# Final norm in pairs of token tiles, short and down chunks spaced out, halo columns by one copy per gate and value pair

### What does this kernel compute?

```python
def block(args):                       # forgetting attention, 128 queries at a time
    i, qi, ci = args
    s = einsum('bhtd,bshd->bhts', qi, k) * scale + ci[..., :, None] - c[:, :, None, :]
    s = where(kpos[None, :] <= qpos[:, None], s, -inf)
    return einsum('bhts,bshd->bthd', softmax(s), v)

def conv_ffn(h, w_up, w_conv, b_conv, w_down):
    a = h @ w_up                                        # D_FF = 2816, gate and value
    a = depthwise_causal_conv(a, w_conv, width=3) + b_conv
    g, val = split(a, 2, axis=-1)
    return (silu(g) * val) @ w_down

h = rms_norm(x, norm_mix_g)
x = x + concat([spatial_gating(h), forgetting_attention(h)], -1) @ w_out
x = x + conv_ffn(rms_norm(x, norm_ffn_g), w_up, w_conv, b_conv, w_down)
return rms_norm(x, norm_final_g)
```

### What was edited?

The down chunks of the segment before move from after up pairs 1, 3, 6, 8, 11, 13 to after 0, 3, 6, 9, 12, 15. The final norm of segments 0 to 5 is done in two halves: token tiles 0 and 1 after up pairs 7 and 8, tiles 2 and 3 after 17 and 18, each half with its own reciprocal square root. Output stores and the next load of x go in the same halves. The short chunks (transposes, the halo up projection AT) get a cost that is 1.5 higher in the dealing out, and TensorE counts it after their last instruction; 22 AT chunks become 11 with double width. The four AG tiles become one tensor with a stride of 520 columns, and one GpSimd copy writes the halo columns of a gate and a value tile; it waits for the taps of both tiles four chunks before.

```diff
-DN_MIX = {1: (1, 0), 3: (1, 1), 6: (2, 0), 8: (2, 1), 11: (3, 0), 13: (3, 1)}
-RS_AFTER = 15
+DN_MIX = {0: (1, 0), 3: (1, 1), 6: (2, 0), 9: (2, 1), 12: (3, 0), 15: (3, 1)}
+REST = 1.5
+OUT_AT = {9: 0, 10: 1, 19: 2, 20: 3}
+X_AT = {12: 0, 21: 1}
...
-        c += [(("T", 0, t, 0), 2.2) for t in range(4)] + [(("TH", 0, 0, 0), 1)]
+        c += [(("T", 0, t, 0), 2.2 + REST) for t in range(4)] + [(("TH", 0, 0, 0), 1)]
...
-                if i == 0:
-                    c.append((("AT", 0, j, 0), 2))
+                if i == 0 and j % 2 == 0:
+                    c.append((("AT", 0, j, 0), 4 + REST))
...
-        AG = [T("AG%d" % i, [128, SEG + 2], F32) for i in range(4)]
+        AGT = T("AG", [128, 4, SEG + 8], F32)
+        AG = [AGT[:, i, 0:SEG + 2] for i in range(4)]
...
-                    if 0 < i < NS - 1 and x == RS_AFTER and y == 0:
+                    if 0 < i < NS - 1 and x == 16 and y == 1:
                         final_sq(i - 1, 3)
...
-            def final_rs(i):
-                v.wait_ge(s_sqf, 4 * i + 4)
-                x = ST[:, 24 + 4 * (i % 2):28 + 4 * (i % 2)]
+            def final_rs(i, lo=0, hi=4):
+                v.wait_ge(s_sqf, 4 * i + hi)
+                x = ST[:, 24 + 4 * (i % 2) + lo:24 + 4 * (i % 2) + hi]
                 step(v.tensor_scalar(out=x, in0=x, scalar1=EPS * D, scalar2=None, op0=ALU.add))
-                rsqrt(x, ST[:, 32:36], ST[:, 49:53])
+                rsqrt(x, ST[:, 32 + lo:32 + hi], ST[:, 49 + lo:49 + hi])
...
-                        if 0 < i < NS - 1 and x == RS_AFTER:
-                            final_rs(i - 1)
-                            final(i - 1, 0)
-                            final(i - 1, 1)
-                        if 0 < i < NS - 1 and x == RS_AFTER + 1:
-                            final(i - 1, 2)
-                            final(i - 1, 3)
+                        if 0 < i < NS - 1 and x in (7, 17):
+                            final_rs(i - 1, x // 10 * 2, x // 10 * 2 + 2)
+                        if 0 < i < NS - 1 and x in (7, 8, 17, 18):
+                            final(i - 1, x // 10 * 2 + x % 10 - 7)
...
-                if i == 0:
-                    p.wait_ge(s_ahalo, x + 1)
-                if u >= 4:
-                    p.wait_ge(s_c0, u - 3)
-                if x < 2 and y == 0:
-                    p.wait_ge(s_lf, c + 1)
-                p.tensor_copy(out=AG[u % 4][:, 0:2], in_=AHALO[:, x, y, 2 * i:2 * i + 2]).then_inc(s_hal, 1)
+                if y == 0:
+                    if i == 0:
+                        p.wait_ge(s_ahalo, x // 2 + 1)
+                    if u >= 4:
+                        p.wait_ge(s_c0, u - 2)
+                    if x < 2:
+                        p.wait_ge(s_lf, c + 1)
+                    p.tensor_copy(out=AGT[:, u % 4:u % 4 + 2, 0:2], in_=AHALO[:, x, :, 2 * i:2 * i + 2]).then_inc(s_hal, 1)
...
                             if k == 7:
                                 r.then_inc(s_lf, 1)
-                            yield 0.275
+                            yield 0.275 + (REST if k == 7 else 0)
```

More of the change, by code:

```diff
@@ L128, in __init__ @@
         for n in range(2):
-            c.append((("OT", 0, n, 0), 2.2))
+            c.append((("OT", 0, n, 0), 2.2 + REST))
         for n in range(2):
@@ L143, in __init__ @@
                 if i + 2 < NS and j in OT_AFTER:
-                    c.append((("OT", i + 1, OT_AFTER.index(j), 0), 2.2))
+                    c.append((("OT", i + 1, OT_AFTER.index(j), 0), 2.2 + REST))
             if i + 1 < NS:
                 if i + 2 == NS:
-                    c += [(("OT", i + 1, n, 0), 2.2) for n in range(2)]
+                    c += [(("OT", i + 1, n, 0), 2.2 + REST) for n in range(2)]
                 for n in range(2):
@@ L152, in __init__ @@
             if i + 1 < NS:
-                c += [(("T", i + 1, t, 0), 2.2) for t in range(4)]
+                c += [(("T", i + 1, t, 0), 2.2 + REST) for t in range(4)]
         self.kinds = [k for k, _ in c]
@@ L335, in build_nc @@
         TH = MASKH[:, :].bitcast(F32)
-        ATR = [T("ATR%d" % i, [128, 2, NT], F32) for i in range(2)]
+        ATR = [DUMPT[:, 128 * i:128 * i + 128].bitcast(F32) for i in range(2)]
         DMP = DUMPT[:, :]
@@ L381, in build_nc @@
         s_wd, s_oain = S("wd_in"), S("oa_in")
-        s_x = [S("x_in%d" % i) for i in range(2)]
+        s_x = [[S("x_in%d_%d" % (i, h)) for h in range(2)] for i in range(2)]
         s_xh = S("xh_in")
@@ L390, in build_nc @@
         s_th, s_gt, s_actt = S("tanh_ready"), S("gate"), S("actt_ready")
-        s_out, s_ost = S("out_ready"), S("out_stored")
+        s_out, s_ost = S("out_ready"), [S("out_stored%d" % h) for h in range(2)]
         NEARLY, NCONST = 5, 10
@@ L573, in load_q, with load_x @@
                 sp.dma_start(out=QR[m % NQR][:, :], in_=qsc[m % 4][:, (m // 4) * SEG:(m // 4 + 1) * SEG]).then_inc(s_q[m % NQR], 16)
-            def load_x(i):
+            def load_x(i, h):
                 if i >= 2:
-                    sp.wait_ge(s_ost, 16 * 4 * (i - 1))
+                    sp.wait_ge(s_ost[h], 16 * 2 * (i - 1))
                 elif i == 1:
                     sp.wait_ge(s_hbh, 1)
-                p = 2 * i + 1
-                sp.dma_start(out=X[i % 2][:], in_=x_d[p * SEG:(p + 1) * SEG, :].rearrange("(t p) f -> p t f", p=128)).then_inc(s_x[i % 2], 16)
+                r = (2 * i + 1) * SEG + h * 256
+                sp.dma_start(out=X[i % 2][:, 2 * h:2 * h + 2, :], in_=x_d[r:r + 256, :].rearrange("(t p) f -> p t f", p=128)).then_inc(s_x[i % 2][h], 16)
             def load_oa(i):
@@ L623, in sync_engine @@
             load_oa(0)
-            load_x(0)
+            load_x(0, 0)
+            load_x(0, 1)
             for i in range(8):
@@ L632, in store_out @@
                 r = i * SEG + t * 128
-                sp.dma_start(out=out_d[r:r + 128, :], in_=X[i % 2][:, t, :]).then_inc(s_ost, 16)
+                sp.dma_start(out=out_d[r:r + 128, :], in_=X[i % 2][:, t, :]).then_inc(s_ost[t // 2], 16)
             lin = 0
@@ L652, in sync_engine @@
                         load_oa(i + 1)
[L653 to L659, removed]
+                    if kind == "UP" and a in (9, 10) and b == 0 and i == 0:
+                        load_x(1, a - 9)
+                    if kind == "UP" and b == 0 and 0 < i < NS - 1 and a in OUT_AT:
+                        store_out(i - 1, OUT_AT[a])
+                    if kind == "UP" and b == 1 and 0 < i < NS - 1 and a in X_AT:
+                        load_x(i + 1, X_AT[a])
                 lin = upto
@@ L663, in sync_engine @@
                     store_out(i, t)
-            sp.wait_ge(s_ost, 16 * 4 * NS)
+            for h in range(2):
+                sp.wait_ge(s_ost[h], 16 * 2 * NS)
         def scalar_engine(a):
@@ L821, in norm_sq @@
                 n_dump()
+                if (i, t) == (1, 0):
+                    a.wait_ge(s_ahalo, NCH // 2)
                 a.activation(out=DMP, in_=X[i % 2][:, t, :], func=AF.Square,
@@ L867, in linear @@
                     a.wait_ge(s_lf, c + 1)
-                    if x >= 2:
-                        a.wait_ge(s_ahalo, x - 1)
-                    a.copy(out=ATR[x % 2][:, :, :], in_=bank(b)[:, 0:2 * NT].rearrange("p (a t) -> p a t", a=2)).then_inc(e, 1)
+                    if x >= 4:
+                        a.wait_ge(s_ahalo, x // 2 - 1)
+                    if x == 0:
+                        n_dump()
+                    a.copy(out=ATR[x // 2 % 2], in_=bank(b)[:, 0:4 * NT]).then_inc(e, 1)
                 elif kind == "UP":
@@ L1266, in tap1 @@
             def tap1(u, cj):
-                v.wait_ge(s_hal, u + 1)
+                v.wait_ge(s_hal, u // 2 + 1)
                 v.wait_ge(s_c2, u + 1)
@@ L1285, in linear @@
                         gate(22 * i - 1)
-                    if x == 0 and y == 0:
-                        v.wait_ge(s_x[i % 2], 16 * (i // 2 + 1))
+                    if x == 0 and y % 2 == 0:
+                        v.wait_ge(s_x[i % 2][y // 2], 16 * (i // 2 + 1))
                     if x == 1 and y == 0:
@@ L1306, in linear @@
                 elif kind == "AT":
-                    at = ATR[x % 2][:, :, :]
+                    at = ATR[x // 2 % 2].rearrange("p (g t) -> p g t", t=NT)
+                    ah = AHALO[:, x:x + 2, :, :].rearrange("p x a t -> p (x a) t")
                     v.wait_ge(*emptied(c))
-                    v.tensor_scalar(out=AHALO[:, x, :, :], in0=at, scalar1=FLAG[:, 0:1], scalar2=None, op0=ALU.mult).then_inc(s_ah1, 1)
-                    v.wait_ge(s_ah1, x + 1)
-                    v.scalar_tensor_tensor(out=AHALO[:, x, :, 2:NT], in0=at[:, :, 0:NT - 2], scalar=FLAG[:, 1:2], in1=AHALO[:, x, :, 2:NT],
+                    v.tensor_scalar(out=ah, in0=at, scalar1=FLAG[:, 0:1], scalar2=None, op0=ALU.mult).then_inc(s_ah1, 1)
+                    v.wait_ge(s_ah1, x // 2 + 1)
+                    v.scalar_tensor_tensor(out=ah[:, :, 2:NT], in0=at[:, :, 0:NT - 2], scalar=FLAG[:, 1:2], in1=ah[:, :, 2:NT],
```

(15 more changed lines are left out.)

### Where does the old version spend its time?

One profiled execution on the slowest core, in us unless ns is written; L12 is line 12 of the kernel. 1 busy time (PEld: TensorE's weight loads), 2 busy tenths in 40 slices (PEclk: granted clock), 3 DMA queues, 4 the chain that ended last, 5 costly groups with the idle time before them and its releaser, 6 DMA issues.

```text
span 2544.8 us, 67437 instructions; the slowest of 8 cores (2532.5 to 2544.8 us)
## 1 busy us (share of the span) xinstructions
PE 2293.5 (90%) x21518; PEld 1122.6 (44%) x21518; DVE 1860.9 (73%) x3418; ACT 1807.4 (71%) x2428; POOL 596.1 (23%) x674
## 2 busy tenths in 40 slices
PE   5898999986879999988998999899899989998997
PEld 2444444445444444434444444444444444444443
DVE  5877777763479957795778677768776786778686
ACT  3566666623768778877887887788787877887462
POOL 1000000001222222322333343323323332332241
PEclk9999999987989999999999999999999999999999
DMA  9989998777334333352335334433343344334231
GB/s 261 266 216 255 265 270 282 219 241 252 95 99 145 114 95 122 99 165 93 118 108 177 96 112 124 166 90 115 126 146 107 97 136 134 118 106 153 84 100 67
DMA packets 233843, 383.94 MB, mean 151 GB/s; under 512 B 18704, under 2 KB 181008, under 8 KB 230304
## 3 DMA queue, kind: packets, MB, share of 16 engines
q1 hardware_dynamic: 233216, 379.04, 48.5%
q10 hardware_dynamic: 288, 0.59, 0.1%
HBM read 318.09 MB, written 61.47 MB: 149 GB/s over the span
## 4 chain that ended last, share of the span: by engine, by line
PE 60%; DVE 14%; issue 12%; ACT 5%; SPq 4%; DMA 3%; DVEq 1%; ACTq 0%; POOL 0%; POOLq 0%; PEldq 0%
PE PS L1736 18%; PE PS L1746 10%; PE PS L1650 10%; PE PS L1627 9%; PE PS L1694 4%; PE PS L1474 3%; ACT PT L920 3%; PE PS L1469 2%; DVE Y L1241 1%; SPq L459 1%; SPq L519 1%; DMA vsc<-VSTG 1%; DVE X L1222 1%; ACT AG L893 1%; DVE ACTT L1250 1%
## 5 line engine op out<-in xcount | busy, mean ns | idle before, releaser
L920 ACT ACTIVATE PT<-PS 128x1024 bf16<-128x1024 f32 (+3 forms) x1152 | 1078.6, 989 | 267.5 <-PE PS L1627 234.2
L1403 POOL TENSOR_TENSOR VP<-VR,WG 128x520 bf16<-128x520 bf16 x288 | 426.2, 1480 | 1446.4 <-PE PS L1650 889.3
L1736 PE MATMUL PS<-HT,WR 128*128 128x512 bf16 x2816 | 734.9, 384 | 29.4 <-ACT AG L893 19.3
L1650 PEld LDWEIGHTS PS<-VP,PT 128*128 128x128 bf16 x8832 | 384.0, 99 | 353.8 <-issue 225.1
L1650 PE MATMUL PS<-VP,PT 128*128 128x65 bf16 x8832 | 469.5, 196 | 21.9 <-DVE OB L1198 21.0
L1627 PE MATMUL PS<-QR,KR 64*128 64x512 bf16 (+2 forms) x2304 | 364.8, 380 | 55.2 <-ACT PT L920 53.5
L1736 PEld LDWEIGHTS PS<-HT,WR 128*128 128x128 bf16 x2816 | 233.8, 98 | 219.1 <-issue 48.1
L1746 PE MATMUL PS<-WD,ACTT 128*128 128x512 bf16 x1232 | 319.2, 381 | 0.0
L1180 DVE TENSOR_TENSOR VP<-VR,WG 128x520 bf16<-128x520 bf16 x288 | 210.0, 733 | 136.4 <-PE PS L1650 134.6
L1277 DVE SCALAR_TENSOR_TENSOR Y<-AG,WC,Y 128x512 f32<-128x512 f32 x332 | 299.0, 905 | 0.0
L1263 DVE TENSOR_SCALAR Y<-AG,WC,BC 128x512 f32<-128x512 f32 x308 | 203.0, 685 | 114.8 <-ACT AG L893 114.5
(11 more groups left out here) (200 smaller groups left out, 2074.7 us busy)
## 6 DMA issues: line engine op xcount, KB each, us to landing
WR<-wusc SPq DMA_DIRECT2D x176, 512.0 KB, 3.6
VR<-vsc SPq DMA_DIRECT2D x288, 130.0 KB, 3.1
KR<-ksc SPq DMA_DIRECT2D x288, 128.0 KB, 3.2
XA<-x SPq DMA_DIRECT2D x15, 2048.0 KB, 15.0
WST<-w_up SPq DMA_DIRECT2D x44, 512.0 KB, 9.1
WR<-wosc SPq DMA_DIRECT2D x16, 1024.0 KB, 5.1
X<-x SPq DMA_DIRECT2D x8, 2048.0 KB, 10.7
out<-X SPq DMA_DIRECT2D x32, 512.0 KB, 2.8
```

The lines of the kernel that those rows point to most:

```text
L920: a.activation(out=PT[s % NPT][:, :, d * 128:512], in_=sc[:, :, d * 128:512], func=AF.Exp).then_inc(s_exp, 1)
L1403: p.tensor_tensor(out=VP[1][n % NPR][:, :].rearrange("p (b c) -> p b c", b=8), in0=VR[n % NVR][:, :].rearrange("p (b c) -> p b c", b=8), i ...
L1650: r = pe.matmul(PSUM[:, o:o + 65], lhsT=PT[s % NPT][:, e, q * 128:(q + 1) * 128], rhs=VP[q // 2][n % NPR][:, (kb % 4) * VW + 65 * e:(kb % ...
L1736: r = pe.matmul(b, lhsT=WR[:, q % 4, k * 256 + y * 128:k * 256 + (y + 1) * 128], rhs=HT[:, k, :], start=(k == 0), stop=(k == 7))
```

### How long did it take before?

| | |
|---|---|
| median of 3 runs | 2545.42 us (2544.86 to 2626.37) |
| the profiled execution | 2546.45 us, span 2544.8 us |
| spans of the 8 cores | 2532.5 to 2544.8 us |
| granted TensorE clock, mean of each core | 0.962 to 0.969 |
| TensorE busy | 2293.5 us (90%) |
| VectorE busy | 1860.9 us (73%) |
| ScalarE busy | 1807.4 us (71%) |
| GpSimd busy | 596.1 us (23%) |
| chain that ended last | PE 60%, DVE 14%, issue 12%, ACT 5%, SPq 4%, DMA 3% |
| GpSimd halo copies (L1418) | x352, 130.6 us |

### What did the forecast say?

TensorE was taken to set the pace, stopping at the final norm's VectorE bursts. From 2545.4 us, 32 (idle time), 4 (clock), 4 (rest after short chunks) and 1 (copies, AT chunks) were subtracted: 2504 us, between 2476 and 2540.

### What happened to the run time?

New time over old: 1.0129, so slower.

The change makes the kernel slower: 2576.3 us at the fastest of six runs against 2542.8, ratio 1.0129 with a 95% interval of 1.0113 to 1.0146, about 33 us. The median of the six, 2720.48 us, is raised by executions in which one die ran at a lower clock; every comparison here is of undisturbed executions or of cores of an undisturbed die.

The account below looks back on a forecast made before the run.

Parts of the forecast that it names:

- on an engine with slack outside the bursts: Final norm on VectorE: a second root of 4.0 us for each segment, paid where the engine was said to have slack.
- ScalarE wait for a free AG tile: At the final norm: VectorE's taps late, ScalarE waits for an AG tile, exponentials late, TensorE waits 38.8 us in all.
- 60% of 54 us of idle TensorE back: Around six final norms: 6 x 9 = 54 us of idle TensorE estimated from two seen, some 60% (32 us) regained.
- a shorter burst: VectorE at the final norm: burst cut from 7.3 us to 4.0 + 1.7 = 5.7 us, down chunks around both halves.
- Twelve stalls in place of six: Final norm halves: each still too long for four AG tiles, twelve stalls of some 5 us for six of 9, 2551 us.
- Clock: TensorE's granted clock, 0.75 and 0.91 around the final norms seen: perhaps 4 us back.
- Rest after short chunks: Short chunks: rest gives their copies time; transposes wait 7.2 us for ScalarE's copy, of which 4 us counted back.
- Half the GpSimd copies: GpSimd copies, with half the AT chunks: touch a mostly idle engine and one segment only, 1 us back together.

### Why was the prediction wrong?

The prediction was 2504 us (2476 to 2540) and the kernel takes 2576 to 2578, 1.29% more than before.

**Main cause.** The final norm in halves needs a second reciprocal root for each of six segments. A root is a chain of twelve small VectorE operations that takes as long for two columns as for four (3.2 us undisturbed for both, mostly 3.9 to 4.3 in this kernel), and the added one stands in a run of three up pairs. The norm part alone (halves and spaced down chunks) cost 1.03% (26 us). With the added root left out of it the kernel stood at 0.9987 of before, 29 us faster than with it, and with root and tiles of the first half kept but moved beside a down chunk at 1.0028, 19 us faster. So it is the added root, and some two thirds of what it costs is its place. The move took the first half's two tiles and its store with it; their share was not tried by itself, but they stayed in place when the root alone was left out.

**The step that failed** is the sentence that the second root is paid "on an engine with slack outside the bursts", at a cost of nothing. VectorE's 73% is a mean over stages. In a run of up pairs it has no slack to speak of. Up pairs 17 to 20 of segments 1 to 6, which VectorE works through without a gap in the kernel before, take it 6.0 us each on the mean (5.0 to 7.7, core 1). TensorE is dealt 3.71 units of list for each attention step and a pair has a cost of 16, so a pair comes every 4.3 steps, and with a median of 1.38 us a step (over four steps at a time) that is 6.0 us as well. VectorE cannot make up a delay in a run of pairs and catches up at the down chunks. The wait was another than the one named, too. The prediction had ScalarE wait for a free AG tile; in the changed kernel it did so for 0.8 us in all (940 to 2340 us), and it stood 47.7 us there before a tanh that needs the gate of the pair before, with the exponentials queued behind it (in one hole ScalarE stood 4.6 us and TensorE 4.0 us).

**A second step failed**, the gain that stood against it: 60% of 54 us of idle TensorE back. The 54 was six times what two norms showed, and these two were the largest. In the 30 us from the start of each of the six roots TensorE was idle 8.7, 6.4, 4.7, 5.3, 5.1 and 5.3 us (kernel before, core 1), 35.5 in all. The first was not a wait for exponentials either but one for the normalisation of a head pair:

```profile
PE PS L1650 <- DVE OB L1198: 8.7, 1, 8.7
```

And a shorter burst gave little: halves and spaced down chunks without the added root brought 3 us (0.9987), not 32.

The Trainium skill, page "VectorE: DVE Perf Modes", section "The TRN2 errata — SBUF-src ops pay a fixed extra latency per instruction", says that VectorE operations on SBUF pay a fixed cost for each instruction, so that many small ones pay it each time. The trace agrees: operations of the root start 0.27 us apart with two columns and with four.

**Point by point.**

- Twelve stalls in place of six was named as the strongest way to the other side, with 2551 us, and held for unlikely. It is what came, and it was mis-sized: it set twelve stalls of 5 us against six of 9, where the six had cost 35.5 us in all. In the changed kernel TensorE is idle 3 to 7 us in the 30 us from the start of each first-half root, 28.9 us in the six segments (core 0), and a stall near the end of each segment stays. Putting the halves into the otherwise changed kernel cost 19 us (2557 to 2560 us in one go, 2576 to 2578 in halves).
- Clock: 4 us were expected back. The granted clock fell instead, from 0.962 to 0.969 down to 0.951 to 0.959, in the stretches of the new holes (0.74 to 0.91). That is the larger part of the loss: in the interleaved part TensorE was 13 us longer idle and 18 us longer busy than before.
- Rest after short chunks: 4 us were expected back. With it and the doubled AT chunks alone the kernel took 1.0037 of before, 9 us more. Segment 0, where the AT chunks are, gained 9.2 us, and segments 2 to 4 lost 16.1. The shifted list put the burst of the final norm right ahead of a head pair's normalisation in segment 2 (those waits rose there from 5.2 to 12.0 us), and the clock was lower in all three segments (idle time rose by 7.5 us only). The wait of transposes for their copy did not change on core 0 (5.7 us in both kernels; the 7.2 us was core 1). This was the second cause, and the prediction did not look at it; why segments 3 and 4 lose is not shown.
- Half the GpSimd copies: worth nothing, as forecast; alone 1.0003 of before, and VectorE waited for a copy for 4.0 us in all, the same as before.

The parts alone multiply to 1.0103 x 1.0037 x 1.0003 = 1.0143, against 1.0129 measured. Two things stay open. Segment 1 loses 10.0 us with the norm part; 4.6 of them stay with the added root left out, and 9.4 with the first half moved, and no run shows why. And no run isolates the spacing of the down chunks: together with the halves it cost nothing once the added root was out, and with the norm in one go after up pairs 17 and 18 and the new costs the kernel took 2557 and 2560 us (two executions), against mostly 2549 to 2552 with the new costs alone, so it brought nothing there.

### What carries over to other kernels?

Splitting a burst repeats its fixed part: a chain of dependent small operations costs the same for two columns as for four, so share one chain, or put both halves where the engine has time. Count the stall at every place where it occurs before multiplying two of them by six. A stall of TensorE costs more than its idle time if the granted clock falls with it: here 13 us of idling came with 18 us of slower matmuls. Read an engine's slack from the stretch in which the added work will stand (its work for one unit of the list against the pace of that unit), not from its share of the span. And any change of costs in a dealt-out list moves the whole list against the other sequence: check which long operations come to stand right ahead of the points where the pace-setting engine waits.

### What was not expected of the hardware?

A VectorE operation on 128x2 elements took 1.02 us where its like take 0.16 to 0.17. It ran beside a GpSimd product and ended with it (1012.62 and 1012.59 us), in the changed kernel:

```profile
1011.03 1.56 POOL L1409 TENSOR_TENSOR VP<-VR,WG 128x520 bf16<-128x520 bf16 x1 [3.62 <-PE PS L1657]
...
1011.60 1.02 DVE L1226 TENSOR_SCALAR ST<-ST 128x2 f32<-128x2 f32 x1
```

The kernel before shows the same: a 128x4 operation of 0.94 us from 1088.93 beside a product of 1.05 us from 1088.79. It is no accident of two places. On cores 0 to 3 of the two kernels, from 720 us on, 98 small operations on the statistics tile (ST) took more than 0.4 us, and every one of them ended within 0.06 us of the end of a GpSimd product that had started before it. Of the small operations that started during such a product only reciprocals (56 in each kernel) were not lengthened. So nearly every root of the final norm, the added one too, is held up once by GpSimd, for about 0.9 us: 3.2 us undisturbed, mostly about 4.1 as it runs. What the time would be without the products was not tried.
